# Value and key stages: six store buffers, half pacing for the sink mixer's value blocks, later loads, norm sums in pairs

### What is the reference?

```python
h = rmsnorm(x, norm1_g[l])
proj = h @ w_in[l]                       # (B, T, 15872)
qa = rmsnorm(proj[..., OFF_QA:OFF_KA].reshape(shp_a), q_norm_a[l])
ka = rmsnorm(proj[..., OFF_KA:OFF_VA].reshape(shp_a), k_norm_a[l])   # per head of 128
va = proj[..., OFF_VA:OFF_QB].reshape(shp_a)
...   # three dilated groups a0 (dilation 1), a1 (4), a2 (16), 8 heads each
kb = rmsnorm(proj[..., OFF_KB:OFF_VB].reshape(Bn, T, B_KV_HEADS, HEAD_DIM), k_norm_b[l])
vb = proj[..., OFF_VB:OFF_GA].reshape(Bn, T, B_KV_HEADS, HEAD_DIM)   # sink mixer: 2 key/value heads
...
merged = gate_a * (o_a @ w_branch_a[l]) + gate_b * (o_b @ w_branch_b[l])
x = x + merged @ w_out[l]
h2 = rmsnorm(x, norm2_g[l])
x = x + jnp.square(jax.nn.relu(h2 @ w_ff1[l])) @ w_ff2[l]
```

### Which lines change?

1. `main_group`: the put-off work is run only where a job is cut in two. A small job of 128 tokens, which is not cut, no longer runs it, so its predecessor's norm sum and its own come together, six matmuls into the next job.
2. `v_group`: blocks of b (256 columns) call `tick()` on every other block.
3. The a0 and b values go round six staging buffers; the two new ones lie where Kt_b and Vt_b will be.
4. The loads of keys and values for the first attention units are issued behind key heads 1, 3 and 5 of a0; before, those of a2 and a1 stood ahead of head 0 and those of a0 behind head 1.

```diff
     def main_group(fns, reads, bi, cut=6):
         P.group("pe", fns[:cut], reads=reads, writes=[bank[bi]])
-        flush_pend()
         if fns[cut:]:
+            flush_pend()
             P.group("pe", fns[cut:], reads=reads, writes=[bank[bi]])
...
-        tick()
+        if ncols == 512 or blk % 2 == 0:
+            tick()
...
-    stages = [(A.at(f"vg{3 + i}", [128, 4, 4, 128], BF16, off + 4096 * i), Buf(f"vg{3 + i}"), 4) for i in range(4)]
+    stages = [(A.at(f"vg{3 + i}", [128, 4, 4, 128], BF16, off + 4096 * (i if i < 4 else i - 6)), Buf(f"vg{3 + i}"), 4)
+              for i in range(6)]
...
     v_slab(GB, 2, 8, 256, 0, stages)
-    load_k(GA2, 0)
-    load_v(GA2, 0)
-    load_k(GA1, 0)
-    load_v(GA1, 0)
     for h in range(8):
         k_head(GA0, h, 1)
-        if h == 1:
+        if h in (1, 3):
+            g_ = GA2 if h == 1 else GA1
+            load_k(g_, 0)
+            load_v(g_, 0)
+        if h == 5:
             load_k(GA0, 0)
             load_v(GA0, 0)
...
-    for b in B_Oc + B_Dc:
+    for b in B_Oc + B_Dc + [B_Kt["b"], B_Vt["b"]]:
         b.inherit(*[st4[1] for st4 in stages])
```

### Where does the old version spend its time?

How to read it: one execution, slowest core, us unless ns; L and a number is a source line. 1 busy time by engine, 2 the same in 40 slices (tenths; PEclk the granted TensorE clock), 3 DMA queues, 4 the chain that set the end, 5 groups by cost and what they waited for, 6 DMA issues and landing times.

```text
span 4679.7 us, 64500 instructions; the slowest of 8 cores (4664.2 to 4679.7 us)
## 1 busy us (share of the span) xinstructions
PE 4616.6 (99%) x23858; PEld 2211.2 (47%) x23858; DVE 1669.1 (36%) x1965; ACT 1393.1 (30%) x2425; POOL 295.2 (6%) x560
## 2 busy tenths in 40 slices
PE   6999999999999999999999999999999999999999
PEld 3544445454555555555444444444444444444444
DVE  3446661112666666666334333210121112111211
ACT  4534440035555555555322233210010001001100
POOL 0000000000111111111100000000000000000000
PEclk9999999999999999999999999999999999999999
DMA  7565455585555665664765676446545654565464
GB/s 201 172 117 113 97 97 95 106 152 107 130 118 134 135 140 125 139 120 102 212 145 142 137 196 197 154 151 198 175 160 158 196 169 157 171 190 165 144 193 146
DMA packets 195028, 696.92 MB, mean 149 GB/s; under 512 B 55968, under 2 KB 78496, under 8 KB 170016
## 3 DMA queue, kind: packets, MB, share of 16 engines
q0 software_dynamic: 57536, 455.12, 41.6%
q1 hardware_dynamic: 137184, 237.67, 16.5%
HBM read 727.70 MB, written 185.20 MB: 195 GB/s over the span
## 4 chain that ended last, share of the span: by engine, by line
PE 96%; DMA 2%; ACT 1%; issue 0%; DVE 0%; SPq 0%; ACTq 0%; POOL 0%; DVEq 0%; POOLq 0%
PE bank L522 22%; PE bank L1119 19%; PE bank L1149 19%; PE bank L419 10%; PE bank L874 9%; PE bank L1045 5%; PE bank L981 5%; PE bank L977 2%; PE bank L537 1%; PE bank L769 1%; PE bank L820 1%; DMA xt<-xe 1%; PE bank L825 1%; DMA vn_b<-vg 1%; PE bank L404 1%; DMA w<-w_in 0%
## 5 line engine op out<-in xcount | busy, mean ns | idle before, releaser
L522 PE MATMUL bank<-hO,w 128*128 128x512 bf16 x3968 | 912.8, 380 | 0.0
L1119 PE MATMUL bank<-h2T,ws 128*128 128x512 bf16 x4096 | 885.2, 379 | 0.0
L1149 PE MATMUL bank<-uT,ws 128*128 128x512 bf16 x4096 | 884.7, 379 | 0.0
L1119 PEld LDWEIGHTS bank<-h2T,ws 128*128 128x128 bf16 x4096 | 400.7, 98 | 483.5 <-issue 0.5
L1149 PEld LDWEIGHTS bank<-uT,ws 128*128 128x128 bf16 x4096 | 400.8, 98 | 483.3
L522 PEld LDWEIGHTS bank<-hO,w 128*128 128x128 bf16 x3968 | 381.8, 98 | 429.9 <-issue 4.1
L1125 ACT ACTIVATE rt<-bank 128x512 f32<-128x512 f32 x256 | 152.8, 597 | 1388.5 <-PE bank L1119 1385.5
L874 PE MATMUL bank<-hO,w 128*128 128x512 bf16 x2048 | 475.1, 379 | 0.0
L1127 DVE SCALAR_TENSOR_TENSOR uT<-bank,rt 128x512 bf16<-128x512 f32 x256 | 177.0, 692 | 702.6 <-ACT rt L1125 697.1
L547 DVE SCALAR_TENSOR_TENSOR kst<-bank,gvec,rb 128x512 bf16<-128x512 f32 (+1 forms) x154 | 293.3, 1905 | 264.5 <-ACT rb L541 261.9
L1153 DVE TENSOR_TENSOR yo<-bank,r2b 128x512 f32<-128x512 f32 x64 | 44.3, 692 | 789.1 <-PE bank L1149 789.1
(11 more groups left out here) (103 smaller groups left out, 3416.4 us busy)
## 6 DMA issues: line engine op xcount, KB each, us to landing
ws<-w1c POOLq DMA_DIRECT2D x64, 2048.0 KB, 9.4
ws<-w2c POOLq DMA_DIRECT2D x64, 2048.0 KB, 10.1
w<-w_in POOLq DMA_DIRECT2D x115, 512.0 KB, 7.8
xt<-xe SPq DMA_DIRECT2D x32, 1024.0 KB, 6.8
w1c<-w_ff POOLq DMA_DIRECT2D x64, 512.0 KB, 7.9
w2c<-w_ff POOLq DMA_DIRECT2D x64, 512.0 KB, 6.7
gz<-zst POOLq DMA_DIRECT2D x128, 256.0 KB, 3.5
gt<-gz SPq DMA_DIRECT2D x128, 256.0 KB, 4.5
```

The lines of the kernel that those rows point to most:

```text
L522: fns = [(lambda e, k=k: e.matmul(psum[bi][:, 0:n], lhsT=wt[:, 128 * k:128 * k + 128], rhs=hB[:, k, :] if last else hsl(k, t0, n), start=( ...
L1119: fns = [(lambda e, k=k, ci=ci, bi=bi, wt=wt, tsl=tsl: e.matmul(psum[bi][:, :], lhsT=wt[:, 512 * k + 128 * ci:512 * k + 128 * ci + 128], r ...
L1149: fns = [(lambda e, j=j, bi=bi, wt=wt: e.matmul(psum[bi][:, :], lhsT=wt[:, 128 * j:128 * j + 128], rhs=uT[:, j, :], start=(j == 0), stop=( ...
```

### How fast was the old version?

| what | us |
|---|---|
| time, median of 3 runs | 4678.84 (4676.12 to 5105.49) |
| the profiled execution, its time | 4681.23 |
| its span, slowest core (core 3) | 4679.7 |
| spans of the 8 cores | 4664.2, 4678.5, 4666.2, 4679.7, 4665.7, 4673.4, 4676.5, 4665.3 |
| PE busy on core 3 | 4616.6 (99%) |
| ACT / DVE busy | 1393.1 (30%) / 1669.1 (36%) |
| core 3, 960 to 980 us: PE busy | 12.31 of 20.00, granted clock 0.81 |

### Did it help?

About level: a run takes 0.4% less time than it did.

| what | before | after |
|---|---|---|
| executions at full clock, us | 4676.12, 4678.84, 4678.95 | 4661.93, 4662.53 |
| ratio, 95% interval | | 0.996 [0.9944, 0.9977] |
| the profiled execution, its time | 4681.23 | 4662.53 |
| its span, slowest core | 4679.7 (core 3) | 4661.0 (core 5) |
| spans of the 8 cores | 4664.2 to 4679.7 | 4657.5 to 4661.0 |

A forecast was written before the change was run, and what follows sets the result against it. The prediction took the kernel as bound by TensorE, busy 99% of the span. Ending the stall brings the slowest core to core 0's 4664.2 us, less 5 us for pairing gives 4659; it predicted 4660 us, range 4653 to 4669.

The forecast's parts named there:

- the stall and its slow clock cost about 12 us: End of the sink mixer's values, core 3: 7.7 us of TensorE stall plus some 4 us of lower clock, about 12 us.
- two more buffers end the stall: Sink mixer's values: two more staging buffers give a store some 14 us more to land, so the 7.7 us stall goes.
- the halved pacing ends no wait that it sees: Weight loads during the value blocks: halved pacing moves transfers but ends no visible wait; no gain counted.
- core 0 shows where the slowest core will end: Whole kernel: core 0, without such a stall, ends 15.5 us before core 3; the slowest core should reach about 4664 us.
- pairing gives about 5 us: Key stage, every core: norm sums wait ten times for a square, 5.5 us; six 512-column matmuls cover it, saving about 5.
- the later loads end no wait: Key and value loads for the first attention units: issuing them later moves transfers but ends no visible wait.
- The rival that weight pieces would come late: First key heads: half the ticks make weight pieces late, three heads each wait about 10 us at low clock, 4690 us.

### Why was the prediction right?

The time forecast was 4660 us, within 4653 to 4669; measured were 4661.93 and 4662.53 us.

**The main cause.** About two thirds of the gain is a stall that is gone, the rest the pairing of norm sums: with the pairing alone taken back the kernel took 4667.23 to 4668.27 us, some 11 us under the 4678.07 to 4683.09 us of the kernel before on the same chip. At the end of the sink mixer's values a store that had not landed held a staging buffer, ACT could not copy a bank into it, and TensorE stood idle, on some of the cores in nearly every execution. The first buffer that was held belonged to the values before, those of a0, and ACT waited longest for that one. Core 3 before, timeline:

```profile
968.63 0.37 ACT L595 CAST vg<-bank 128x256 bf16<-128x256 f32 x1 [12.29 <-DMA vn_a<-vg]
```

Only the second wait, 7.20 us, which ended at 977.19 us, was for a store of the sink mixer's own values. On core 3 the stretch from the first to the second key head took 27.12 us with the stall (from where TensorE fell idle, 966.31 us, to 993.43) and 15.41 us without it, in the changed kernel as on core 0 before: 11.7 us. The stretch from the second key head to the first attention step became 7.0 us shorter, nearly all of it by the pairing (170.7 us before, from 993.43 to 1164.12 us; 163.7 us after, from 980.63 to 1144.29 us). Core 3 ended 20.4 us sooner; the other 1.7 us lie ahead of the key heads, where TensorE was done with the values 1.1 us sooner, and behind the attention's start.

**The step "the stall and its slow clock cost about 12 us" was right.** 2.84 + 4.84 = 7.7 us of idle time are in the waits, and the other 4.0 us in matmuls at the lower clock between and behind them: the 16 matmuls that took 5.93 us take 3.62 us in the changed kernel, the small job 1.06 us and not 1.87, the six matmuls behind it 1.46 us and not 2.24, 3.9 us together.

**The step "two more buffers end the stall" was right, and only half of the truth.** With a tick on every value block again and six buffers, stores landed as late as 31.4 us and nothing waited for them: 4660.22 and 4661.77 us. But the prediction said that the halved pacing ends no wait that it sees, and that was wrong. With four buffers and the halved pacing the kernel took 4660.47 to 4661.74 us, no core stalled, and none of the sink mixer's stores took over 12.2 us, none of the last a0 stores over 17.7 us. The pacing thins the loads that kept the stores from landing: the weight queue's share of the DMA engines went from 101.8% to 60.5% in the 30 us of this stage, and the median landing from 23.9 to 5.3 us. With both taken back the stall returned, 7.95 us on one core with the key and value loads left late, and 8.28 us on one with only the pairing kept. Either part is enough; the second is spare. The prediction looked for what waits, and not for what made the store late: a block of 256 columns takes 1.745 us, one of 512 columns 3.48 us, so one tick a block asked for loads about twice as fast.

**The step "core 0 shows where the slowest core will end" was near by luck.** Core 0 ended 15.5 us before core 3, and only 11.7 us of that were the stall: TensorE was done with the values 3.1 us sooner there, before any stall. It was the quickest of the four cores on which TensorE did not stall (4664.2, 4665.3, 4665.7 and 4666.2 us), and the slowest core comes down to the last of such cores. That base was 2 us too low, the 5 us for the pairing were too small, and the two errors nearly cancel. In the changed kernel core 0 began its key heads 1.65 us later than before and ended at 4659.5 us, and the slowest, core 5, was the last of the eight to begin them, at 966.96 us (the first at 963.64), and ended at 4661.0 us. Nor was core 0 free of late stores: ACT waited 5.0 us for one, only TensorE did not stand still.

**The step "pairing gives about 5 us" was too small.** In the key stage of core 3 the stretch shrank by 7.0 us. With the pairing alone taken back the same stretch took 170.4 us on core 0 (979.60 to 1150.02 us), so 6.7 us of this are the pairing's; where the other 0.3 us come from is not traced. A head took 16.38 us instead of 15.63. Cores ended at a median of 4664.6 us against 4658.9, 5.7 us apart; in the one traced execution of each, those without pairing began the key heads about 1 us sooner (median 963.9 us against 965.0). The mechanism was the one forecast, six large matmuls that cover the square; the size was read from the waits, 5.5 us, and they show only 0.48 us of idle time a head. From the start of the six large matmuls to that of the norm sum that waited behind them it was 1.94 us, with pairing 1.29 us: a wait cost 0.65 us, since without it the norm sum starts before the shown end of the six. The last 0.1 us is the other norm sum, which takes 0.32 us between the small job and the large ones and 0.21 us in the pair.

**The step "the later loads end no wait" held.** With the key and value loads at their old places and the rest of the change kept the kernel took 4660.08 and 4661.4 us.

**The rival that weight pieces would come late, at 4690 us, did not happen.** No matmul of the key stage waited for a weight piece; the one wait for a projection weight piece in the changed kernel, at most 2.3 us on any core, is that of a value block and was there before (2.4 us on core 0).

**Why a stall of some cores costs the whole kernel.** In the kernel before, 43 of 92 core spans on one chip and 20 of 64 on another were over 4668 us, on different cores from execution to execution. The time is that of the slowest of eight, so nearly every execution is as long as a stalled core: in the one whose cores all ended by 4666.2 us, the unchanged kernel took 4667.77 us. That is also the time of the change without its pairing (4667.23 to 4668.27 us). Pairing alone, on the second chip, brought the median core from 4664.9 to 4658.1 us and left the stall, so the kernel took 4666.14 to 4674.89 us against 4667.77 to 4683.71, and its ratio, 0.9989 [0.9967, 1.0011], shows almost nothing.

What stays open: why stores land late on some cores and not on others. From 938 to 968 us before, the weight queue moved about the same on all eight (3.52 to 3.67 MB), but its packets took 87.6 to 91.0% of the DMA engines' time on the four cores without a TensorE stall and 99.0 to 105.4% on the four with one. And late cores come by neighbours: of the 78 pairs (cores 0 and 1, 2 and 3, 4 and 5, 6 and 7) in all executions of the kernel before, 57 had exactly one core over 4668 us, 3 both and 18 none; paired as 0 and 2, 1 and 3 and so on, 33 had one, 15 both and 30 none. So it looks like a matter between neighbours; no run here shows what they would share.

### What carries over to other kernels?

When a store holds a buffer, ask both how many buffers stand between its issue and the next use (here 21 to 23 us), and which traffic makes it late, and count the stores of the stage before too; a pacer that counts blocks speeds up by itself when the blocks get shorter. Where the time is that of the slowest of several cores, compare the spans of all cores before: the slowest of the cores without a stall shows where the time will end, and the difference between two cores also holds what they had gained or lost earlier. A small job between large ones is better not followed by a wait on its own result: let the next large job run first and do the put-off work of both in one go.

### What did the runs show of the hardware?

A TensorE stall of 7.7 us cost 11.7 us, 4.0 us of them in matmuls at the lower granted clock. On core 3 the engine stood idle for 2.84 us and, with about 4 us of work between, for 4.84 us; the granted clock went from 1.00 (2.4 GHz) toward the lower level (1.2 GHz, 0.5), 0.58 in the 5 us from 975 to 980 us on core 3 before, and the stretch from 985 us on was the first at 1.00 again. A store of 128 KB landed after 5.3 us in the median while the weight queue had 60.5% of the DMA engines, and after 23.9 us at 101.8%. A wait shown as 0.48 us of idle time cost TensorE 0.65 us from start to start: the six matmuls ahead of it are shown with 1.46 us, and where nothing waits the next matmul starts 1.29 us after the first of them. Of two neighbouring cores with the same work mostly one alone had the late stores (57 of 78 pairs).
